# Five gate products of the merge's first column, computed during the last attention head

**Profiler page.** How to read it: one execution, slowest core, us unless ns; L and a number is a source line. 1 busy time by engine, 2 the same in 40 slices (tenths; PEclk the granted TensorE clock), 3 DMA queues, 4 the chain that set the end, 5 groups by cost and what they waited for, 6 DMA issues and landing times.

```text
span 1703.1 us, 36349 instructions; the slowest of 8 cores (1689.8 to 1703.1 us)
## 1 busy us (share of the span) xinstructions
PE 1624.5 (95%) x12448; PEld 932.5 (55%) x12448; DVE 828.0 (49%) x1609; ACT 908.0 (53%) x1711; POOL 431.7 (25%) x557
## 2 busy tenths in 40 slices
PE   5899998999999999999998999999999999999998
PEld 2454554556667676676775555554454444444443
DVE  4673564562433433334332222324787486584781
ACT  4665664662766766766679222223664264362561
POOL 1110110000211112112111323234833343343442
PEclk9999999999999999999999999999999999999999
DMA  9651001009346246244334613116582443442421
GB/s 296 203 162 38 32 26 32 20 26 131 48 54 67 36 57 85 36 57 55 55 47 88 152 50 100 50 50 193 157 289 106 96 171 104 144 149 75 156 92 50
DMA packets 102226, 163.22 MB, mean 96 GB/s; under 512 B 72864, under 2 KB 75168, under 8 KB 92832
## 3 DMA queue, kind: packets, MB, share of 16 engines
q1 hardware_dynamic: 78576, 134.50, 26.8%
q0 software_dynamic: 23040, 25.69, 12.4%
q10 hardware_dynamic: 432, 0.72, 0.2%
HBM read 160.63 MB, written 30.15 MB: 112 GB/s over the span
## 4 chain that ended last, share of the span: by engine, by line
PE 86%; ACT 4%; issue 4%; DVE 3%; DMA 1%; POOL 1%; ACTq 0%; DVEq 0%; SPq 0%; POOLq 0%
PE psum L381 53%; PE psum L1127 10%; PE psum L1681 9%; PE psum L1271 6%; PE psum L1604 5%; ACT arena L1251 2%; ACT arena L537 1%; DVE arena L529 1%; DMA arena<-x 1%; PE psum L514 1%; PE psum L841 1%; DVE arena L1637 1%; ACT arena L480 0%; PE psum L784 0%; DMA arena<-arena 0%
## 5 line engine op out<-in xcount | busy, mean ns | idle before, releaser
L381 PE MATMUL psum<-arena 128*128 128x512 bf16 (+3 forms) x6796 | 1125.7, 312 | 35.5 <-ACT arena L537 9.1
L381 PEld LDWEIGHTS psum<-arena 128*128 128x128 bf16 x6796 | 566.2, 99 | 458.2 <-issue 60.2
L1251 ACT ACTIVATE arena<-psum,arena 128x512 bf16<-128x512 f32 (+1 forms) x576 | 371.1, 651 | 153.5 <-PE psum L381 141.9
L1637 DVE SCALAR_TENSOR_TENSOR arena<-psum,arena 128x511 f32<-128x511 f32 x352 | 255.1, 747 | 50.3 <-POOL arena L1626 21.0
L1104 DVE CAST arena<-psum 128x512 bf16<-128x512 f32 (+3 forms) x164 | 104.2, 643 | 257.8 <-PE psum L1127 133.9
L1127 PE MATMUL psum<-arena 128*128 128x512 bf16 (+3 forms) x896 | 219.2, 348 | 3.7 <-DVE arena L1104 2.6
L1271 PE MATMUL psum<-arena 128*128 128x129 bf16 x2112 | 214.7, 221 | 5.5 <-issue 3.4
L1271 PEld LDWEIGHTS psum<-arena 128*128 128x128 bf16 x2112 | 155.6, 98 | 72.5 <-issue 5.0
L1681 PE MATMUL psum<-arena 128*128 128x512 bf16 x704 | 153.1, 379 | 0.3
L1620 ACT ACTIVATE arena<-psum,arena 128x512 f32<-128x512 f32 x176 | 135.6, 778 | 23.1 <-PE psum L381 21.2
L1256 POOL TENSOR_TENSOR arena<-arena 128x128 bf16<-128x128 bf16 x128 | 57.9, 459 | 341.1 <-ACT arena L1251 339.7
(11 more groups left out here) (118 smaller groups left out, 1211.3 us busy)
## 6 DMA issues: line engine op xcount, KB each, us to landing
arena<-wup_scr SPq DMA_DIRECT2D x44, 1024.0 KB, 5.9
arena<-x SPq DMA_DIRECT2D x33, 512.0 KB, 5.5
arena<-w_merge SPq DMA_DIRECT2D x32, 512.0 KB, 7.3
arena<-w_mem SPq DMA_DIRECT2D x12, 1024.0 KB, 9.8
wup_scr<-w_up POOLq DMA_DIRECT2D x11, 1024.0 KB, 14.3
arena<-x SPq DMA_DIRECT2D x8, 1024.0 KB, 8.7
out<-arena SPq DMA_DIRECT2D x15, 512.0 KB, 3.0
arena<-w_fox POOLq DMA_DIRECT2D x24, 256.0 KB, 5.1
```

The source lines that it names most:

```text
L381: ins = e.matmul(out_ap, lhsT=l, rhs=r, start=(i == 0), stop=(i == n - 1))
L1251: pg.add("act", lambda e: e.activation(out=pt.ap[:, c0:512], in_=bank(lgb)[:, 0:512 - c0], func=AF.Exp, scale=float(P) ** -0.5, bias=bias_ ...
L1637: pg.add("dve", lambda e, ups=ups, yb=yb, cidx=cidx, sh=sh, jw=jw, ag=ag, w_=w_: e.scalar_tensor_tensor(out=yb.ap[:, ag, sh:w_], in0=ups[: ...
```

**Timings so far.**

| what | value |
|---|---|
| time, median of 3 runs | 1704.55 us (1704.47 to 1710.46) |
| the profiled execution's own time | 1704.59 us |
| its span on the slowest core (core 5) | 1703.1 us; the cores lie between 1689.8 and 1703.1 us |
| TensorE busy | 1624.5 us, 95% of the span |
| ScalarE busy | 908.0 us, 53% |
| VectorE busy | 828.0 us, 49% |
| GpSimd busy | 431.7 us, 25% |

**Computes.**

```python
h = rmsnorm(x, norm_mix_pre[l])
...
h_a = h_a.reshape(B, S, ML_V).astype(x.dtype) * jax.nn.sigmoid(o_m)
y_a = h_a @ w_branch_a[l]
...
h_b = forgetting_attention(q_f, k_f, v_f, log_fg)       # 8 heads of 128
y_b = h_b.reshape(B, S, FOX_W) @ w_branch_b[l]
# g_a, g_b = h @ (two 1024x1024 blocks of w_in)
merged = jax.nn.sigmoid(g_a + b_gate_a[l]) * y_a + jax.nn.sigmoid(g_b + b_gate_b[l]) * y_b
x = x + rmsnorm(merged @ w_out[l], norm_mix_post[l])
```

**Patch.** Five groups are taken out of the merge's column 0 and issued one matmul at a time in head 7, from step 20 on: gate a and b of step 1, gate a of step 2, and gate b and a of step 0, in banks 2 and 3. The results of the first three are copied by VectorE into a new buffer `pre`, from which the sigmoid reads later; those of step 0 stay in their banks. The weight load of column 0 moves from step 8 to step 1 of the head. Of its casts, the two gate weights go to VectorE at step 14, and the two branch weights are cast at step 30; before, all four were at step 40, on GpSimd and VectorE in turn.

```diff
+            MT0, MTW = P - 2, 410
+            pre = cw("pre", [3, MTW], F32)
+            PRE = {(1, 2): 0, (1, 3): 1, (2, 2): 2}
...
-            def wd_cast(cc_):
+            def wd_cast(cc_, which=(0, 1, 2, 3), eng=None):
...
-                for i_ in range(4):
-                    eng_ = "pool" if i_ % 2 == 0 else "dve"
+                for i_ in which:
+                    eng_ = eng or ("pool" if i_ % 2 == 0 else "dve")
...
+            fill = []
+            for dt_, i_, bk_ in ((1, 2, 2), (1, 3, 3), (2, 2, 2), (0, 3, 3), (0, 2, 2)):
+                for kc_ in range(KC):
+                    def fl(dt_=dt_, i_=i_, bk_=bk_, kc_=kc_):
+                        buf, t0, rd = merge_src(i_, dt_)
+                        pg.add("pe", lambda e: e.matmul(bank(bk_)[:, 0:MTW], lhsT=Wd[0].ap[:, i_, kc_, :],
+                                                        rhs=buf.ap[:, kc_, t0:t0 + MTW], start=(kc_ == 0), stop=(kc_ == KC - 1)),
+                               reads=[(Wd[0].u, i_)] + rd, writes=[bank_u[bk_]])
+                        if kc_ == KC - 1 and dt_:
+                            sl_ = PRE[(dt_, i_)]
+                            pg.add("dve", lambda e: e.tensor_copy(out=pre.ap[:, sl_, :], in_=bank(bk_)[:, 0:MTW]),
+                                   reads=[bank_u[bk_]], writes=[(pre.u, sl_)])
+                    fill.append(fl)
...
-                    if hl == 7 and nl == 8:
+                    if hl == 7 and nl == 1:
                         wd_load(0)
-                    if hl == 7 and nl == 40:
-                        wd_cast(0)
+                    if hl == 7 and nl == 14:
+                        wd_cast(0, (2, 3), "dve")
+                    if hl == 7 and nl == 30:
+                        wd_cast(0, (0, 1))
+                    if hl == 7 and nl >= 20 and fill:
+                        fill.pop(0)()
                     softm(n)
...
+                    gate_in = {}
                     for i in range(4):
...
+                        src, _, rd = merge_src(i, dt)
+                        gate_in[i] = (bank(bs[i])[:, 0:w_], bank_u[bs[i]])
+                        if cc == 0 and (dt, i) in PRE:
+                            gate_in[i] = (pre.ap[:, PRE[(dt, i)], :], (pre.u, PRE[(dt, i)]))
+                            continue
+                        if cc == 0 and dt == 0 and i > 1:
+                            continue
                         mm_group(bank(bs[i])[:, 0:w_],
                                  [(wd.ap[:, i, kc, :], src.ap[:, kc, t0:t0 + w_]) for kc in range(KC)],
                                  bank_u[bs[i]], [(wd.u, i)] + rd)
```

More of the change, by code:

```diff
@@ L1340, in wd_cast, with merge_src @@
                            reads=[(wstg.u, i_)], writes=[(wd_.u, i_)])
+            def merge_src(i, dt):
+                t0 = MT0 + dt * MTW
+                buf = (haT, hbT, xnT_own, xnT_own)[i]
+                if i > 1:
+                    rd = [(buf.u, NPRE + j) for j in range(t0 // P, (t0 + MTW - 1) // P + 1)]
+                elif i == 0:
+                    rd = [haT]
+                else:
+                    rd = [(buf.u, (h, e0 if e0 else "E")) for h in range(8) for (e0, n0) in EXT_TILES
+                          if e0 * P < t0 + MTW and (e0 + n0) * P > t0]
+                return buf, t0, rd
+            fill = []
[11 more added lines that the diff above has]
+                    fill.append(fl)
             qk(0)
@@ L1381, in build_program @@
                    writes=[(mergedT.u, (kc, 0)) for kc in range(KC)])
-            MT0, MTW = P - 2, 410
+            assert not fill
             for cc in range(KC):
@@ L1389, in build_program @@
                     dstep += 1
-                    srcs = (haT, hbT, xnT_own, xnT_own)
+                    gate_in = {}
                     for i in range(4):
[L1392 to L1399, removed]
+                        src, _, rd = merge_src(i, dt)
[5 more added lines that the diff above has]
+                            continue
                         mm_group(bank(bs[i])[:, 0:w_],
@@ L1402, in build_program @@
                                  bank_u[bs[i]], [(wd.u, i)] + rd)
[L1403 to L1408, removed]
+                    pg.add("act", lambda e, gi=gate_in[2][0], w_=w_, cc=cc: e.activation(
+                        out=sga.ap[:, 0:w_], in_=gi, func=AF.Sigmoid, bias=bg_pp.ap[:, cc:cc + 1]),
+                        reads=[gate_in[2][1], bg_pp], writes=[sga])
+                    pg.add("act", lambda e, gi=gate_in[3][0], w_=w_, cc=cc: e.activation(
+                        out=sgb.ap[:, 0:w_], in_=gi, func=AF.Sigmoid, bias=bg_pp.ap[:, 8 + cc:9 + cc]),
+                        reads=[gate_in[3][1], bg_pp], writes=[sgb])
                     pg.add("dve", lambda e, bs=bs, w_=w_: e.tensor_tensor(out=m1.ap[:, 0:w_], in0=bank(bs[0])[:, 0:w_],
```

**Outcome.** The kernel needs nearly the same time, 0.45% less.

| what | before | after |
|---|---|---|
| time, median of 6 runs | 1704.9 us (1704.47 to 1710.46) | 1697.91 us (1692.05 to 1698.85) |
| ratio | | 0.9955, 95% interval 0.9938 to 0.9972 |
| span, slowest core | 1703.1 us (core 5) | 1697.2 us (core 7) |
| span, all cores | 1689.8 to 1703.1 us | 1684.4 to 1697.2 us |

The time fell by 0.45%, with an interval of 0.28 to 0.62%. That interval, 5 to 11 us, is too wide to sort causes of one microsecond, and within one execution the cores differ by some 10 us already at step 5 of the last head (886.2 to 896.6 us before). So the experiments are read by two stretches of the profiled execution, on every core: the last head, from its extra-query score matmuls (they belong to step 5) to its last value matmul, and the merge, from there to its last gate-a sigmoid.

What follows compares the result with a forecast made beforehand. The prediction took a TensorE-ScalarE loop to pace the last head and TensorE alone the merge. Taking out 7.0 us less a 1 us allowance gave 6 us off 1704.9, so 1698.6 us, range 1696.0 to 1704.0.

Steps and rivals of the forecast that it cites:

- the forecast's sum: Last head and merge: 7.0 us taken out less 1 us allowed gives 6 us, and everything behind the merge moves up.
- The room in a step: Last head, steps 20 to 59: a filled step of 1,438 columns takes an estimated 0.62 us, below the 0.68 us pitch.
- The loop from score matmul to exponential and back: Last head: a TensorE-ScalarE loop paces steps at 0.68 us each; with products added, the two interleaved loops only shift in phase.
- The feared way to a slower kernel: Last head: each product stretches the loop by 0.175 us, giving back all 7 us; with late weights, ends near 1708 us.
- late weights: Last head: the cast weights come some 3 us late for step 20 and hold up TensorE's queue.
- 7.0 us for the matmuls taken out: Merge start: 40 of 120 products of 410 columns leave, at 0.175 us each, 7.0 us less.
- 1 us that the head would need to settle into the denser order: Last head: 1 us allowed for the phase shift of the two interleaved loops and for the diagonal steps.
- TensorE stays the limit, so nothing more is gained: Merge: the first steps' sigmoids can start sooner, but TensorE still sets the pace, so no further gain.

**Why the prediction was right.**

**The main cause.** The kernel got faster because 40 matmuls of 410 columns, 173 ns each, left the merge, where TensorE works almost without a break, for the last attention head, where TensorE was waiting for ScalarE. The head didn't grow: 44.5 us on the median of the eight cores before and after. The merge went from 222.9 to 216.6 us. With the products added to the head but not taken out of the merge, head and merge together took 267.7 us against 267.4 before and 261.1 after the change: adding is free, and taking out is the whole gain.

**The time.** Forecast were 1698.6 us; measured were 1697.91. Head and merge together account for 267.4 - 261.1 = 6.3 us, against the 6 us of the forecast's sum. The other 0.7 us of the 7.0 between the medians can't be assigned: the stretch behind the merge is 0.7 us shorter on the median of the cores (536.3 and 535.6 us), but the cores spread over 4 us there (535.0 to 539.8), and over 10 before the last head (466 to 477 in either kernel).

**The room in a step: right.** The forecast took the column rate of a full step of an earlier head (0.43 ns) and said that a step with the product needs 0.62 us of a 0.68 us pitch. The trace of after shows 0.62 us as the shorter of two gaps between score matmuls and 1.36 us for two steps, as before. With every early product done twice, the pitch became 0.79 us and the head grew by 3.6 us, so columns are what limits, and one product is about what fits.

**The loop from score matmul to exponential and back: right.** The feared way to a slower kernel was that each product, ahead of the value matmuls in TensorE's order, would delay the next score matmul and stretch the loop by its 0.175 us, with late weights on top. Neither happened: TensorE's wait for the exponential fell from 5.4 to 1.2 us, and the products themselves never waited. A product runs in the time in which the next score matmul couldn't have started anyway, because its bank still awaited the exponential; the value matmuls behind it are for an exponential of two steps ago and have time.

**Two terms mis-sized, which nearly cancelled.** The sum was 7.0 us for the matmuls taken out, less 1 us that the head would need to settle into the denser order. The head needed 0.0. But "TensorE stays the limit, so nothing more is gained" overlooked that something could be lost: 40 matmuls at 0.1733 us are 6.9 us (the forecast's 0.175 counted the end of the last matmul of a stretch into the price of each), and only 6.3 us came off the merge. That the sum of 6 us came so near to 6.3 is in part luck. The loss has two parts of 0.35 us each, and 6.9 - 0.35 - 0.35 = 6.2:

- TensorE reaches the branch-B group of step 1 earlier, 4.2 us into the merge, and waits 0.35 us (median of the cores) for a semaphore that also counts the last tile's transfer. With a semaphore of its own for that transfer the merge took 216.3 us, 0.3 less.
- TensorE waits at the start of column 1 for a GpSimd cast: 0.25 us already before the change, 0.61 us after it. With GpSimd's casts one step earlier as well the merge took 215.7 us, 7.2 less than before the change, because then both the new 0.35 us and the older 0.25 are gone (6.9 + 0.25 = 7.2).

**What stays open.** The added 0.35 us at column 1 isn't due to the shorter column, since it came too in the kernel that added the products and shortened nothing. It is a delay of VectorE that every kernel has, before the change as well, at the same count of its instructions; the copies and the cast that the change adds to VectorE's work move it to a product that the cast waits for. What VectorE does at that count is not shown. Whether the two further edits shorten the device time was not shown either, only the merge.

**What to carry to other kernels.**

Look for a stretch in which the engine that limits elsewhere waits in a loop with another one, and count its room in that engine's own unit (columns here): what a full step takes per column, against the pitch of the loop. Work that needs none of the loop's results can be put there in pieces that fit into one turn, and one piece of 0.175 us a turn was free where two cost 3.6 us over 40 turns. Then look at what the shortened stage reaches earlier: waits that had slack, such as a semaphore shared with a later transfer, take a part of the gain.

**What was not expected of the hardware.**

The two halves of a pair of steps settle into unequal gaps (0.58 and 0.78 us before, 0.62 and 0.74 us with the product), and the pair keeps its 1.36 us to the hundredth. The gaps became equal (0.79 and 0.79 us) with every early product computed twice, when TensorE was busy all the time. The same GpSimd cast took 1.90 us when VectorE wasn't casting beside it and 2.35 us where VectorE's own casts had started 1.55 us earlier (958.69 and 960.24 us).

VectorE starts one instruction of its stream 0.35 us late, without a wait that explains it, at the same count in six programs and on all eight cores (ahead of the 1,980th in the trace). A few instructions more on an engine that has room can move such a delay to a place where the limiting engine waits for it.
